# One 8 KB row in place of two 4 KB pieces for the gate and up weights of a mixture of experts

## The chip, the cores and the metric

The kernel runs on one core of a Trainium2 chip. The time is the device time of one execution in microseconds. Three executions of the kernel before took 1182.72, 1188.69 and 1191.87 us (median 1188.69). The profiled execution took 1184.59 us.

## The reference

The kernel computes two small transformer blocks on one sequence of 256 tokens of width 1024, in float32. The first block has a mixer of two kinds of recurrent heads (RWKV-7 and mLSTM), then a mixture of experts. The second block has gated linear attention and window attention, a dense MLP, a pooling mixer, and a second MLP. The change touches only the weights of the mixture of experts:

```
hg  = einsum('sd,edf->sef', xs, w_gate)      # 32 experts, d = 1024, f = 256
hu  = einsum('sd,edf->sef', xs, w_up)
act = silu(hg) * hu * cw                     # cw: 2 of the 32 experts per token
out = einsum('sef,efd->sd', act, w_down)
```

Each expert has a gate, an up and a down matrix of 1 MB (1024 x 256 x 4 bytes), 96 MB in all, and every one of them is read once.

## The kernel before

The mixture of experts runs over twelve items (`ITEMS`). Eight "main" items (m0 to m7) each take a block of four experts (`QE` = 4), with room for 32 tokens per expert. Four "over" items (o0 to o3) take tokens that did not fit. The order is m0 m1 m2 o0 m3 o1 m4 o2 m5 o3 m6 m7, items 0 to 11.

The work of item i on TensorE: `gate_up(i, 0)` and `gate_up(i, 1)` multiply the tokens by the gate and by the up half (64 matmuls each, line 2730, in eight steps k of 128 rows of d; four experts to a step); `scatter(i - 1)` (line 2772) adds the outputs of the item before; `gather` (lines 2709, 2710) picks tokens for the next pair of items; `turn` (2739, 2741) transposes; `down(i)` (line 2757) multiplies by the down weights in two halves f of 16 matmuls each. Where an over item is near, `gate_up(i + 1, 0)` stands before `down(i)` and `gate_up(i + 1, 1)` behind it. So the order from m3 on is: down f1 of a main item, gate_up(over, up half), scatter, gather, turn, gate_up(next main, gate half), down(over), gate_up(next main, up half), scatter, turn, gate_up(next over, gate half), down(main).

The weights and their buffers:

- A half (gate or up of one item, 4 MB) has number n = 2i + half and one of three homes, n mod 3: two in `ring`, the third in four areas of `arena` (`third_gu`). A home is filled again when TensorE has finished half n - 3: the semaphore `t_gu` counts the halves done.
- Down weights (4 MB per item) have one buffer, `down_w`, in two halves f. Each is filled again when `t_dn` says that the same half of the item before is done.
- Main items are loaded from SyncE's queue (SP) in `sp_moe`, strictly in this order for each main item: gate, up, down f0, down f1, each behind its wait. Halves come from `main_half_in` (lines 631 and 634), down weights from `down_in` (line 621, rows of 4 KB).
- Over items are loaded by GpSimd (POOL) with indirect gathers in the order gate, up, down, four gathers each (`over_half_in`, line 643, and `over_down_in`, line 652). A row index past the end is skipped, and with these inputs the gathers move next to nothing. They still issue 128 rows each, and TensorE waits for all four (`half_landed`, `down_landed`).

`half_landed` is the wait of TensorE for a half. Partition p holds rows 8p to 8p + 7 of d of each expert, which lie together in memory: 8 KB. Before, the half came in two pieces r of 4 KB per partition and expert (r = 0 has k 0 to 3, r = 1 has k 4 to 7), and `gate_up` waited for piece r at k = 4r. In the `ring` homes a piece is one transfer of 2 MB; in the third home it is four of 512 KB.

Of the 16 main halves, numbers 0 and 1 are loaded before the items begin. The other 14 are numbers 2 to 5 (m1, m2), 8 and 9 (m3), 12 and 13 (m4), 16 and 17 (m5), 20 to 23 (m6, m7). Numbers 2, 5, 8, 17, 20 and 23 live in the third home.

Of the kernel before, what the change touches and what calls it, by code (L numbers as in the profile page):

```python
# [20 lines left out]
P = 128  # L21
D = 1024
# [12 lines left out]
SLOT = 2048  # L35
# [3 lines left out]
QE = 4  # L39
# [8 lines left out]
HOMES = 3  # L48
FILLS = {2 * i + half: sum(1 for n in range((2 * i + half) % HOMES, 2 * i + half, HOMES) if ITEMS[n // 2][0] == "main")
         for i in range(NI) for half in range(2)}  # L50
# [64 lines left out]
def program(nc, A, out):  # L115
    ctx = ExitStack()
    with ctx:
# [3 lines left out]
        def sem(name):  # L121
            return ctx.enter_context(nc.semaphore(name))
# [22 lines left out]
        def area(kb, words):  # L145
            return arena[:, int(kb * KB):int(kb * KB) + words]
# [65 lines left out]
        t = {s: sem("t_" + s) for s in "n w m r i o q e bn bg bs bo l0 pn pp l1".split()}  # L212
# [63 lines left out]
        third_gu = (0, 8, 40, 16)  # L276
        gu_w = ring[:, :, :].rearrange("p (c e) n -> p c e n", c=2)
# [71 lines left out]
        moe_in = ring_in[0:6]  # L349
        over_in = [sem(f"over_in{i}") for i in range(3)]  # L350
        third_in = [sem(f"third_in{i}") for i in range(2)]
# [271 lines left out]
        def main_half_in(sp, i, half):  # L623
            q, n = ITEMS[i][1], 2 * i + half
            s_ = n % HOMES if i else half
            if n >= HOMES:
                sp.wait_ge(t_gu, n - HOMES + 1)
            w = A[("moe_w_gate", "moe_w_up")[half]][0][QE * q:QE * q + QE].rearrange("e (p r t) n -> p e r (t n)", p=P, r=2)
            for r in range(2):
                if s_ < 2:  # L630
                    sp.dma_start(gu_w[:, s_, :, D * r:D * r + D], w[:, :, r, :]).then_inc(moe_in[2 * s_ + r], 16)
                else:
                    for b in range(QE):
                        sp.dma_start(area(third_gu[b] + 4 * r, D), w[:, b, r, :]).then_inc(third_in[r], 16)  # L634

        def over_half_in(pool, i, half):
            o, n = ITEMS[i][1], 2 * i + half
# [15 lines left out]
                                        in_offset=bass.IndirectOffsetOnAxis(ap=pick_i[:, QE * o + b:QE * o + b + 1], axis=0),  # L653
                                        bounds_check=NE * P - 1, oob_is_err=False).then_inc(over_in[2], 16)

        def half_landed(pe, i, half, r):
            kind, o = ITEMS[i]
            n = 2 * i + half
            if kind == "over":
                pe.wait_ge(over_in[half], 16 * QE * (o + 1))  # L660
            elif n % HOMES < 2:
                c = 2 * (n % HOMES) + r
                pe.wait_ge(moe_in[c], len(range(c, len(stream), RING)) * 16 + 16 * (FILLS[n] + 1))
            else:
                pe.wait_ge(third_in[r], 16 * QE * (FILLS[n] + 1))

        def down_landed(pe, i, f):
            kind, n = ITEMS[i]
# [14 lines left out]
        def sp_moe(sp):  # L683
            sp.wait_ge(v["e"], STEP["e.rk"])
            for i in range(1, NI):
                kind, q = ITEMS[i]
                if kind == "main":
                    for half in range(2):
                        main_half_in(sp, i, half)
                    for f in range(2):  # L690
                        sp.wait_ge(t_dn, 2 * i - 1 + f)
                        down_in(sp, q, f)
            sp.wait_ge(t_gather, 2 * NI)
            sp.dma_start(nrm_b, A["final_norm_w"].rearrange("(o n) -> o n", o=1).to_broadcast([P, D])).then_inc(nrm_in, 16)

        def sp_tail(sp):
# [20 lines left out]

            sp.wait_ge(v["y"], STEP["y.done1"])
            main_half_in(sp, 0, 1)
            sp.wait_ge(g["y"], STEP["y.free"])  # L720
            sp.dma_start(w_rt[:, :, 0:32], A["moe_w_router"][0].rearrange("(p t) n -> p t n", t=8)).then_inc(rt_in, 16)
# [12 lines left out]
            for n in (19, 20, 21):  # L734
                gv_chunk(sp, n)
            sp.wait_ge(t_out, 4)
            main_half_in(sp, 0, 0)
            for n in (22, 23):
                gv_chunk(sp, n)
# [1574 lines left out]
        def _(pe):  # L2314
# [29 lines left out]
            c = Counter(pe, t["w"])  # L2344
# [117 lines left out]
            c = Counter(pe, t["r"])  # L2462
# [53 lines left out]
            c = Counter(pe, t["i"])  # L2516
# [108 lines left out]
            c = Counter(pe, t["o"])  # L2625
# [17 lines left out]
            for j in range(4):  # L2643
# [6 lines left out]
                for k in range(KT):  # L2650
                    w = ring[:, k // 2, :].rearrange("p (t n) -> p t n", t=2)[:, k % 2, 512 * (j % 2):512 * (j % 2) + 512]
# [10 lines left out]
            c = Counter(pe, t["e"])  # L2662
# [51 lines left out]
            def gate_up(i, half):  # L2714
                if i == 0:
                    pe.wait_ge(a_gv, 5)
                elif i == 1:
                    pe.wait_ge(v_fin, 1 + FIN[2, 0])
                elif half == 0:
                    pe.wait_ge(v_turn, 3 * i - 3)  # L2720
                home = (2 * i + half) % HOMES
                for k in range(KT):
                    if k % 4 == 0:
                        half_landed(pe, i, half, k // 4)
                        pe.wait_ge(a_hg, 2 * (i // 2) + k // 4 + 1)
                        pe.wait_ge(v_hg, 2 * (i // 2) + k // 4 + 1)
                    for j in range(QE):
                        rows = slice(CAPQ * j, CAPQ * j + CAPQ)
                        w = gu_w[:, home, j, :] if home < 2 else area(third_gu[j], SLOT)
                        ins = nc.tensor.matmul(ps[rows, 4 + i % 2, FE * half:FE * half + FE],  # L2730
                                               hT[:, k, P * (i % 2) + CAPQ * j:P * (i % 2) + CAPQ * j + CAPQ],
                                               w[:, FE * k:FE * k + FE], start=k == 0, stop=k == KT - 1, skip_group_check=True)
                ins.then_inc(t_gu, 1)
# [56 lines left out]
            for i, (kind, _) in enumerate(ITEMS):  # L2790
                ahead = i < NI - 1 and "over" in (kind, ITEMS[i + 1][0])
                both_next = i % 2 and i < NI - 1
                if i == 0 or "over" not in (kind, ITEMS[i - 1][0]):
                    gate_up(i, 0)
                    gate_up(i, 1)
                if i:
                    scatter(i - 1)
                if both_next:
                    gather(i // 2 + 1, 0)
                turn(i)  # L2800
                if both_next:
                    gather(i // 2 + 1, 1)
                if i == 0:
                    gv_columns(3, ps[:, 5, 0:8])
                    gv_columns(4, ps[:, 5, 8:16]).then_inc(t_fin, 1)
                    for h in range(2):
                        gv_gate(2, h, h)
                    for h in range(2):
                        gv_gate(5, h, 2 + h)
                if ahead:  # L2810
                    gate_up(i + 1, 0)
                down(i)
                if ahead:
                    gate_up(i + 1, 1)
# [30 lines left out]
            c = Counter(pe, t["bg"])  # L2845
# [63 lines left out]
            c = Counter(pe, t["bs"])  # L2909
            pe.wait_ge(a["bp"], STEP["bp.a"])  # L2910
            for j in range(6):
                hs = range(4 * j, 4 * j + 4) if j < 2 else range(2 * (j - 2), 2 * (j - 2) + 2)
                n = P if j < 2 else 2 * P
                if bs_bank[j] == 5:
                    pe.wait_ge(v_fin, 1 + FIN[1, 0])
                for i, h in enumerate(hs):
                    q = slice(0, P) if j < 2 else slice(P, 2 * P)
# [29 lines left out]
            for j in range(6):  # L2947
                if j % 2 == 0:
                    pe.wait_ge(a["bs"], STEP[f"bs.exp{j // 2}"])
                for i in range(4):  # L2950
                    n = 4 * j + i
# [34 lines left out]
            c = Counter(pe, t["pp"])  # L2986
# [57 lines left out]
```

## Time and profile before

| what | value |
|---|---|
| profiled execution | 1184.59 us, span of the core 1182.8 us |
| median of three runs | 1188.69 us |
| mixture of experts | about 338 to 594 us of the span |
| TensorE granted clock, mean | 0.923 |
| moved by DMA, whole span | 287.57 MB |
| transfers of line 631 | 20 of 2048 KB (10 halves) |
| transfers of line 634 | 48 of 512 KB (6 halves) |
| transfers of line 621 | 16 of 2048 KB |
| gathers of GpSimd | 48 |

Times in the rows are us from the first instruction. A row of a timeline gives start, duration, engine, line, operation, tiles and count; in brackets stands the idle time before it and what ended it. PE is the matmul side of TensorE. "SPq" is the queue of SyncE, where the duration is that of issuing. A row of landings gives the time from issue to landing of the transfers in it. 0.5 of the granted clock is 1.2 GHz and 1.0 is 2.4 GHz. The DMA share is the mean busy share of the 16 DMA engines.

### The profile page before, as it was taken

The numbers are of one execution on the slowest core, as the hardware profiler recorded it, in microseconds if no ns is written. First come the engines' busy times: TensorE is split into PE (matmuls) and PEld (weight loads), VectorE is DVE, ScalarE is ACT, GpSimd is POOL, SyncE is SP. The second block draws the span as 40 slices with busy tenths as digits, with TensorE's granted clock in tenths as the row PEclk, the third lists the DMA queues.
The fourth block names the chain that finished last, engine by engine and source line by source line (L and its number), as shares of the span: only waits on it lengthen the run. The fifth ranks groups of instructions, "written<-read, shape, count | busy, mean of one in ns | idle before, by whom it ended". The sixth has DMA issues, their size and how long they took to land.

```text
span 1182.8 us, 17506 instructions
## 1 busy us (share of the span) xinstructions
PE 1030.5 (87%) x7244; PEld 767.4 (65%) x7244; DVE 612.6 (52%) x806; ACT 349.3 (30%) x463; POOL 165.1 (14%) x241
## 2 busy tenths in 40 slices
PE   5999967999948789998559988799999878999994
PEld 1689843977425455554238777588888756888883
DVE  0377477555363423332067774766755576634523
ACT  1231034221121111111024133655444226644520
POOL 7302013001110234330030000111111030000000
PEclk9899877988977999999879989899999968999997
DMA  9976748323499999999999630467576282456410
GB/s 333 365 252 228 269 150 326 139 109 140 156 402 397 395 400 390 398 387 389 365 299 378 247 139 4 161 229 286 213 270 223 66 311 71 143 179 231 176 71 36
DMA packets 114104, 287.57 MB, mean 243 GB/s; under 512 B 16414, under 2 KB 42342, under 8 KB 114034
## 3 DMA queue, kind: packets, MB, share of 16 engines
q1 hardware_dynamic: 95538, 247.01, 56.1%
q10 hardware_dynamic: 6544, 25.18, 5.5%
q0 software_dynamic: 11952, 14.38, 4.0%
q8 instruction: 51, 0.84, 0.3%
q14 instruction: 19, 0.16, 0.0%
HBM read 335.79 MB, written 2.62 MB: 286 GB/s over the span
## 4 chain that ended last, share of the span: by engine, by line
PE 69%; DMA 12%; DVE 10%; SPq 3%; ACT 3%; issue 2%; POOL 1%; DVEq 0%; ACTq 0%; POOLq 0%
PE ps L588 31%; DMA arena<-in_moe_w_down_dram 7%; PE ps L2364 6%; PE ps L2730 4%; PE ps L2757 3%; PE ps L2366 2%; PE ps L2652 2%; DMA macc<-in_ada_w_dram 2%; PE ps L2541 2%; DMA ring<-in_ada_w_dram 2%; PE ps L2835 2%; SPq L782 2%; PE ps L2709 1%; SPq L634 1%; PE ps L1249 1%
## 5 line engine op out<-in xcount | busy, mean ns | idle before, releaser
L593 DVE TENSOR_TENSOR ring_parts<-ring,arena_parts 128x2048 fp32r<-128x2048 f32 x68 | 153.4, 2286 | 47.1 <-ACT arena_parts L1137 41.5
L588 PE MATMUL ps<-arena_parts,macc_parts 128*128 128x512 f32 x512 | 165.9, 396 | 0.0
L588 PE MATMUL ps<-arena_parts,gate_parts 128*128 128x512 f32 x288 | 114.6, 398 | 9.6 <-DVE hT_parts L593 9.6
L588 PE MATMUL ps<-ring_parts,gate_parts 128*128 128x512 f32 x288 | 113.5, 394 | 0.0
L588 PE MATMUL ps<-arena_parts,hT_parts 128*128 128x512 f32 x288 | 113.4, 394 | 0.0
L588 PEld LDWEIGHTS ps<-arena_parts,macc_parts 128*128 128x128 f32 x512 | 96.2, 188 | 19.5
L588 PE MATMUL ps<-ring_parts,macc_parts 128*128 128x512 f32 x256 | 99.8, 390 | 0.0
L1137 ACT CAST arena_parts<-ring 128x2048 fp32r<-128x2048 f32 x32 | 60.3, 1908 | 80.3 <-DMA ring<-in_mlp_w_dram 44.5
L2364 PE MATMUL ps<-hT,ring 128*128 128x256 f32 x288 | 69.0, 404 | 1.4 <-DVE hT L560 1.4
L588 PEld LDWEIGHTS ps<-arena_parts,gate_parts 128*128 128x128 f32 x288 | 55.0, 191 | 22.0 <-DVE hT_parts L593 10.6
L2730 PE MATMUL ps<-ring,hT 128*32 128x256 f32 x1024 | 60.4, 388 | 5.8 <-DMA ring<-in_moe_w_gate_dram 3.5
L2364 PEld LDWEIGHTS ps<-hT,ring 128*128 128x128 f32 x288 | 58.6, 205 | 10.3 <-issue 1.4
L481 POOL TENSOR_TENSOR small<-small,nhalf 128x1 f32<-128x1 f32 x14 | 8.0, 575 | 392.9 <-DVE small L515 322.4
L588 PEld LDWEIGHTS ps<-arena_parts,hT_parts 128*128 128x128 f32 x288 | 54.9, 191 | 11.7
L588 PEld LDWEIGHTS ps<-ring_parts,gate_parts 128*128 128x128 f32 x288 | 55.1, 191 | 11.2
L1117 ACT CAST arena_parts<-ring 128x2048 fp32r<-128x2048 f32 x32 | 60.2, 1912 | 6.9 <-DMA ring<-in_mlp_w_dram 6.5
L2073 DVE SCALAR_TENSOR_TENSOR macc_parts<-ps,small,macc_parts 128x512 fp32r<-128x512 f32 x24 | 16.9, 746 | 86.4 <-ACT macc_parts L1482 86.4
L593 DVE TENSOR_TENSOR macc_parts<-ps,macc_parts 128x512 fp32r<-128x512 f32 x32 | 22.1, 690 | 73.3 <-ACT macc_parts L1161 73.3
L2757 PE MATMUL ps<-arena,gate 128*32 128x512 f32 x384 | 46.0, 609 | 13.2 <-DMA arena<-in_moe_w_down_dram 11.9
L2730 PEld LDWEIGHTS ps<-ring,hT 128*32 128x32 f32 x1024 | 33.1, 112 | 33.1 <-issue 9.4
L588 PEld LDWEIGHTS ps<-ring_parts,macc_parts 128*128 128x128 f32 x256 | 48.2, 188 | 9.3
L1482 ACT ACTIVATE macc_parts<-ps,small 128x512 fp32r<-128x512 f32 x24 | 15.2, 684 | 107.2 <-PE ps L2757 107.2
(572 smaller groups left out, 1747.0 us busy)
## 6 DMA issues: line engine op xcount, KB each, us to landing
ring<-in_mlp_w_dram SPq DMA_DIRECT2D x40, 1024.0 KB, 8.0
arena<-in_moe_w_down_dram SPq DMA_DIRECT2D x16, 2048.0 KB, 12.7
ring<-in_ada_w_dram SPq DMA_DIRECT2D x29, 1024.0 KB, 7.9
ring<-in_mlp_w_dram ACTq DMA_DIRECT2D x24, 1024.0 KB, 7.1
ring<-in_moe_w_up_dram SPq DMA_DIRECT2D x10, 2048.0 KB, 18.4
ring<-in_moe_w_gate_dram SPq DMA_DIRECT2D x10, 2048.0 KB, 17.5
arena<-in_ada_w_dram SPq DMA_DIRECT2D x15, 1024.0 KB, 7.1
ring<-in_w_in_dram SPq DMA_DIRECT2D x13, 1024.0 KB, 6.8
```

The costliest lines, as they stand in the source:

```text
L588: ins = nc.tensor.matmul(o, l, r, start=start and i == 0, stop=stop and i == 2, skip_group_check=True)
L593: return eng.tensor_tensor(lo, x, hi.bitcast(F32), ALU.subtract)
L782: sp.dma_start(ring[:, i % RING, :].rearrange("p (t n) -> p t n", t=8), A["attn_w_in_2"][0].rearrange("(t p) n -> p t n", t=8)[:, :, c0:c0 ...
L1117: nc.scalar.copy(mlp_hi[s_], ring[:, s_, :]).then_inc(a_w2, 1)
L1137: nc.scalar.copy(mlp_hi[s_], ring[:, s_, :]).then_inc(a_w1, 1)
L2364: ins = nc.tensor.matmul(o, w[:, k, P * j:P * j + P], hT[:, k, :], start=k == 0, stop=k == KT - 1)
L2366: ins = nc.tensor.matmul(o, hT[:, k, P * j:P * j + P], w[:, k, :], start=k == 0, stop=k == KT - 1)
L2541: return nc.tensor.matmul(o, lhs[rows, gi, hh], rhs[rows, gi, hh], start=True, stop=True)
L2652: ins = nc.tensor.matmul(ps[:, 4 + j, :], hT[:, k, P * (j // 2):P * (j // 2) + P], w, start=k == 0, stop=k == KT - 1)
L2730: ins = nc.tensor.matmul(ps[rows, 4 + i % 2, FE * half:FE * half + FE], hT[:, k, P * (i % 2) + CAPQ * j:P * (i % 2) + CAPQ * j + CAPQ], w[ ...
L2757: ins = nc.tensor.matmul(ps[rows, 6 + h, :], tb[:, P * f + CAPQ * j:P * f + CAPQ * j + CAPQ], down_w[:, j, f, 512 * h:512 * h + 512], star ...
L2835: ins = nc.tensor.matmul(o, w[:, k, P * j:P * j + P], hT[:, k, :], start=k == 0, stop=k == KT - 1)
```

## The change

A main half is loaded with one transfer per home in `ring`, or one per expert in the third home, whose rows are the whole 8 KB per partition and expert. So 20 transfers of line 631 become 10, and 48 of line 634 become 24, with the same bytes in the same places. One semaphore per home is left, and `gate_up` waits for the whole half ahead of its first matmul, where it waited for the second piece at k = 4. The down weights and the gathers of the over items are as before.

```
--- before.py
+++ after.py
@@ -625,13 +625,12 @@
             s_ = n % HOMES if i else half
             if n >= HOMES:
                 sp.wait_ge(t_gu, n - HOMES + 1)
-            w = A[("moe_w_gate", "moe_w_up")[half]][0][QE * q:QE * q + QE].rearrange("e (p r t) n -> p e r (t n)", p=P, r=2)
-            for r in range(2):
-                if s_ < 2:
-                    sp.dma_start(gu_w[:, s_, :, D * r:D * r + D], w[:, :, r, :]).then_inc(moe_in[2 * s_ + r], 16)
-                else:
-                    for b in range(QE):
-                        sp.dma_start(area(third_gu[b] + 4 * r, D), w[:, b, r, :]).then_inc(third_in[r], 16)
+            w = A[("moe_w_gate", "moe_w_up")[half]][0][QE * q:QE * q + QE].rearrange("e (p t) n -> p e (t n)", p=P)
+            if s_ < 2:
+                sp.dma_start(gu_w[:, s_, :, :], w).then_inc(moe_in[2 * s_], 16)
+            else:
+                for b in range(QE):
+                    sp.dma_start(area(third_gu[b], SLOT), w[:, b, :]).then_inc(third_in[0], 16)
 
         def over_half_in(pool, i, half):
             o, n = ITEMS[i][1], 2 * i + half
@@ -653,16 +652,16 @@
                                         in_offset=bass.IndirectOffsetOnAxis(ap=pick_i[:, QE * o + b:QE * o + b + 1], axis=0),
                                         bounds_check=NE * P - 1, oob_is_err=False).then_inc(over_in[2], 16)
 
-        def half_landed(pe, i, half, r):
+        def half_landed(pe, i, half):
             kind, o = ITEMS[i]
             n = 2 * i + half
             if kind == "over":
                 pe.wait_ge(over_in[half], 16 * QE * (o + 1))
             elif n % HOMES < 2:
-                c = 2 * (n % HOMES) + r
+                c = 2 * (n % HOMES)
                 pe.wait_ge(moe_in[c], len(range(c, len(stream), RING)) * 16 + 16 * (FILLS[n] + 1))
             else:
-                pe.wait_ge(third_in[r], 16 * QE * (FILLS[n] + 1))
+                pe.wait_ge(third_in[0], 16 * QE * (FILLS[n] + 1))
 
         def down_landed(pe, i, f):
             kind, n = ITEMS[i]
@@ -2720,8 +2719,9 @@
                     pe.wait_ge(v_turn, 3 * i - 3)
                 home = (2 * i + half) % HOMES
                 for k in range(KT):
+                    if k == 0:
+                        half_landed(pe, i, half)
                     if k % 4 == 0:
-                        half_landed(pe, i, half, k // 4)
                         pe.wait_ge(a_hg, 2 * (i // 2) + k // 4 + 1)
                         pe.wait_ge(v_hg, 2 * (i // 2) + k // 4 + 1)
                     for j in range(QE):
```

## Rows read from the trace of the kernel before

**Rows 1.** The page: busy time of TensorE, and in 40 slices of the span DMA and GB/s.

```profile
PE 1030.5 (87%) x7244; PEld 767.4 (65%) x7244; DVE 612.6 (52%) x806; ACT 349.3 (30%) x463; POOL 165.1 (14%) x241
...
DMA  9976748323499999999999630467576282456410
GB/s 333 365 252 228 269 150 326 139 109 140 156 402 397 395 400 390 398 387 389 365 299 378 247 139 4 161 229 286 213 270 223 66 311 71 143 179 231 176 71 36
```

**Rows 2.** Chain that ended last, 440 to 500 us, by line and two pieces (start, us).

```profile
by line: DMA arena<-in_moe_w_down_dram 41.7%; PE ps L2730 23.5%; PE ps L2757 18.0%; PE ps L2772 5.7%; PE ps L2709 4.7%; PE ps L2710 4.6%; DVE hT L2036 1.7%; issue 0.5%
...
448.57 11.68 DMA arena<-in_moe_w_down_dram
...
480.01 13.31 DMA arena<-in_moe_w_down_dram
```

**Rows 3.** Timeline, SyncE's queue: the down weights' issues.

```profile
446.86 2.08 SPq L621 DMA_DIRECT2D arena<-in_moe_w_down_dram  x2
...
478.29 2.08 SPq L621 DMA_DIRECT2D arena<-in_moe_w_down_dram  x2
...
543.98 2.08 SPq L621 DMA_DIRECT2D arena<-in_moe_w_down_dram  x2
```

**Rows 4.** Stretches: length, five engines' busy time, clock, DMA share, GB/s.

```profile
343.00:378.00 35.00, 24.93 (x208) 17.01 (x209) 18.50 (x56) 4.70 (x9) 0.51 (x1) 0.70 1.03 409
...
446.00:449.00 3.00, 3.00 (x40) 1.06 (x36) 0.00 (x0) 0.42 (x1) 2.39 (x3) 1.00 0.99 312
...
544.00:547.00 3.00, 3.00 (x48) 1.34 (x44) 0.58 (x1) 1.27 (x2) 0.00 (x0) 1.00 0.85 235
608.00:618.00 10.00, 7.97 (x31) 4.15 (x29) 5.08 (x6) 2.41 (x5) 6.55 (x10) 0.83 1.10 348
```

**Rows 5.** Timeline, TensorE, down products (L2757), with idle time before.

```profile
444.89 3.62 PE L2757 MATMUL ps<-arena,gate 128*32 128x512 f32 x32
...
460.29 1.93 PE L2757 MATMUL ps<-arena,gate 128*32 128x512 f32 x16 [0.50 <-DMA arena<-in_moe_w_down_dram]
...
476.33 3.62 PE L2757 MATMUL ps<-arena,gate 128*32 128x512 f32 x32
...
493.36 1.93 PE L2757 MATMUL ps<-arena,gate 128*32 128x512 f32 x16 [1.51 <-DMA arena<-in_moe_w_down_dram]
...
525.98 1.92 PE L2757 MATMUL ps<-arena,gate 128*32 128x512 f32 x16 [1.69 <-DMA arena<-in_moe_w_down_dram]
...
557.30 3.23 PE L2757 MATMUL ps<-arena,gate 128*32 128x512 f32 x16 [3.11 <-DMA arena<-in_moe_w_down_dram]
...
588.76 1.92 PE L2757 MATMUL ps<-arena,gate 128*32 128x512 f32 x16 [3.09 <-DMA arena<-in_moe_w_down_dram]
```

**Rows 6.** Timeline, TensorE, around the whole-half wait.

```profile
387.23 3.66 PE L2730 MATMUL ps<-arena,hT 128*32 128x256 f32 x64 [2.33 <-DVE early L1642]
...
413.24 3.58 PE L2730 MATMUL ps<-arena,hT 128*32 128x256 f32 x32 [3.18 <-DMA arena<-in_moe_w_up_dram]
418.55 1.93 PE L2730 MATMUL ps<-arena,hT 128*32 128x256 f32 x32 [1.72 <-DMA arena<-in_moe_w_up_dram]
...
428.85 1.92 PE L2757 MATMUL ps<-arena,gate 128*32 128x512 f32 x16 [0.57 <-DMA arena<-in_moe_w_down_dram]
...
482.11 1.93 PE L2730 MATMUL ps<-ring,hT 128*32 128x256 f32 x32 [0.44 <-DMA ring<-in_moe_w_up_dram]
```

**Rows 7.** Gathers of o1's down weights (462 to 468 us): first issue, landings.

```profile
463.04 0.99 POOL L652 DMA_INDIRECT arena<-in_moe_w_down_dram,early  x1 [12.26 <-PE ps L2757]
...
DMA to landing us min/median/max: 6.3/6.6/7.0
```

**Rows 8.** Packets by queue, 468 to 474 us (q1 SyncE, q0 GpSimd).

```profile
q1 hardware_dynamic: 587, 2.34, 99.2%
q0 software_dynamic: 551, 0.00, 5.6%
```

**Rows 9.** Landings of the gathers of line 643 issued 508 to 515 us.

```profile
DMA to landing us min/median/max: 4.0/7.1/7.3
```

More of the change, by code:

```diff
@@ L627, in main_half_in @@
                 sp.wait_ge(t_gu, n - HOMES + 1)
[L628 to L634, printed above, removed]
+            w = A[("moe_w_gate", "moe_w_up")[half]][0][QE * q:QE * q + QE].rearrange("e (p t) n -> p e (t n)", p=P)
+            if s_ < 2:
+                sp.dma_start(gu_w[:, s_, :, :], w).then_inc(moe_in[2 * s_], 16)
+            else:
+                for b in range(QE):
+                    sp.dma_start(area(third_gu[b], SLOT), w[:, b, :]).then_inc(third_in[0], 16)
         def over_half_in(pool, i, half):
@@ L654, in over_down_in, with half_landed @@
                                         bounds_check=NE * P - 1, oob_is_err=False).then_inc(over_in[2], 16)
-        def half_landed(pe, i, half, r):
+        def half_landed(pe, i, half):
             kind, o = ITEMS[i]
@@ L661, in half_landed @@
             elif n % HOMES < 2:
-                c = 2 * (n % HOMES) + r
+                c = 2 * (n % HOMES)
                 pe.wait_ge(moe_in[c], len(range(c, len(stream), RING)) * 16 + 16 * (FILLS[n] + 1))
             else:
-                pe.wait_ge(third_in[r], 16 * QE * (FILLS[n] + 1))
+                pe.wait_ge(third_in[0], 16 * QE * (FILLS[n] + 1))
         def down_landed(pe, i, f):
@@ L2722, in gate_up @@
                 for k in range(KT):
+                    if k == 0:
+                        half_landed(pe, i, half)
                     if k % 4 == 0:
-                        half_landed(pe, i, half, k // 4)
                         pe.wait_ge(a_hg, 2 * (i // 2) + k // 4 + 1)
```

## The prediction

> **What bounds the kernel now.** I read the page first: DMA is full in slices 12 to 20 of 40, the mixture of experts, at 387 to 402 GB/s [rows 1]. This looks as if loading set the pace, so that faster rows would be worth their whole saving. The chain says less. From 440 to 500 us 41.7% of it is DMA, and all of that is down weights, whose rows don't change; 55.8% is TensorE [rows 2]. The two long pieces are the last half of the down weights of m3 and m4. The queue shows why: SyncE issues these loads at 446.86, 478.29 and 543.98 us, when TensorE has finished a down half of the over item before [rows 3], and just there DMA runs short: 312 GB/s at 446 to 449, 235 at 544 to 547, against 409 in a full stretch [rows 4]. The gate and up halves queued earlier have run out. From m3 on the stage is a loop: the down weights of a main item land at L (460.29, 493.36, 525.98, 557.30 [rows 5]); TensorE works through the over item and releases the buffer at T; the next down weights take T to the next L. L to T is 18.0 us (478.29 - 460.29, and the same from 525.98 to 543.98), and T to L is 13.4 (446.86 to 460.29) or 13.3 [rows 3, 5]; from T = 478.29 it is 15.1, since some queue was left. The steps between the L are 31.4, 33.1, 32.6 and 31.3 us, 31.5 to the end and 31.4 from 428.85 [rows 5, 6]. Only from 387 to 429 us and from 547 to 588 us is loading itself the bound.
>
> **Part 1: faster rows.** Transfers of 4 KB rows run at 409 GB/s; those of line 782, at 608 to 618 us, have rows of 1 KB (256 columns of 4 bytes) and run at 348 [rows 4]. With 16 engines this is 160.2 ns a row and 47.1 ns, so 37.7 ns for each KB and 9.4 ns a row. By the same line 8 KB takes 311.0 ns, which is 421 GB/s. No row shows 8 KB rows on this queue; the ends are 320.4 (rows cut at 4 KB again, no gain; a loss has no row that would price it) and 301.6 (both fixed parts gone, twice the gain). I take 311, which is the line through the two rows. A half is 4.194 MB: 10.26 us becomes 9.95, 0.31 less; 14 halves save 4.3 us, and 30 fewer transfers with one completion entry per engine at most 0.3. On the path lie only the two loading-bound stretches with two halves each: numbers 4, 5 before 428.85 (0.6) and 22, 23 before 588.76 (0.6). In the loop it drains a queue that is empty anyway, and of the 15.1 us behind 478.29 some goes. Halves 0 and 1 land long before their use.
>
> The Trainium skill ("DMA: Bandwidth & Descriptors", "Why small descriptors are slow") puts the cost of a packet at about 3 cycles beside 32-byte beats; by it 4 KB rows would pay 2.3% and 8 KB rows 1.2%, a saving of 1.6 us over the 14 halves where the rows say 4.3.
>
> **Part 2: one wait for the whole half.** SyncE issues fewer transfers; it costs nothing and gives nothing, since its next step waits for TensorE. TensorE no longer starts on piece 0. Where the half has landed before, nothing changes. Number 5 is late: its pieces were used at 413.24 and 418.55 us, after waits of 3.18 and 1.72 [rows 6]. Now all of it waits until 418.55 - 0.6 = 417.9. Before, 1.9 us of work was left then and ended at 420.4. Now 64 matmuls are left, after some 6 us of idling; after 3.18 us of idling 32 of them took 3.58 us, the next 32 took 1.93 [rows 6], so 5.5 us: they end at 423.4, 3.0 us later. TensorE had 0.57 us of slack at 428.85 [rows 6], so L there moves by +2.4 us, to 431.3. At full speed it would be 3.7 us and +0.5. Behind these matmuls wait scatter, turn, the gate half of o0, and SyncE's load of number 8; that one still has queue ahead of it. Number 13 waited 0.44 us for its second piece [rows 6]; it would cost about 1 us of the 1.51 us of slack at 493.36 [rows 5], and less when TensorE comes later. Number 23 moves the up half of m7 by about 3 us at the end, where the slack is 3.09 [rows 5]. So part 2 gives +2.4 at the first place and about 0 elsewhere.
>
> **Part 3: the gathers of the over items.** They aren't edited, but they share the 16 engines with the longer rows. From 468 to 474 us the engines passed 587 packets of SyncE's queue and 551 of GpSimd's [rows 8]. One gather is 128 rows and 16 completions, nine per engine; they move nothing, yet each waits its turn behind a 4 KB row. On a nearly empty queue a gather lands in 4.0 us [rows 9], on a full one in 6.3 to 7.0 [rows 7]. With one turn for one row, nine packets need 9 x 160 = 1.44 us now and 9 x 311 = 2.8 us behind 8 KB rows. The down gathers of o1 are first issued at 463.04 us, while numbers 12 and 13 are in the queue. The first would land after 6.3 + 1.4 = 7.7 us, the fourth after 7.7 + 3 x 2.8 = 16.1, at 479.1. TensorE wants them at 476.33 [rows 5], which is 13.3 us after the first issue. So it waits 2.8 us, and T moves by that. The distance of 13.3 us is the same for o0 (444.89 [rows 5]) and, in the loop, for o2 and o3. Below: if the engines let several small packets pass in a turn, nothing is lost. Above: if the other delay of the full queue (6.3 - 4.0 - 1.4 = 0.9 us) doubles too, 3.7 us.
>
> What covers them now is slack: 6.3 + 3 x 1.44 = 10.6 us for the four against the 13.3. No other work hides the rest. Gate and up gathers of over items are wanted later and are not on the path.
>
> **The sum**, as L of each item. First place +2.4 (431.3). For o0 the queued halves 8 and 9 run out at about 447.5 (L of 428.85, less 0.6, less 1.9 for landing as an estimate out of the 13.4 - 10.3 us that issue and landing take together, plus two halves of 9.95, plus 1.1 for 108 packets of gathers at 5.6% of 6 us for 34 [rows 8]) or a little before, after which the gathers pass freely and land by about 448.8; wanted at 431.3 + 16.0 = 447.3, so 1.5 us. L of m3 = 431.3 + 18.0 + 1.5 + 13.4 = 464.2, +3.9. Then each step is 18.0 + 2.8 + 13.4 = 34.2 for 33.1, 32.6 and 31.3: +5.0, +6.6, +9.5. The step to the end loses 0.4 in net (0.6 saved by halves 22 and 23, little lost in part 2): **+9.1 us**. The profiled execution, 1184.59 (its span and 1.8), becomes 1193.7. It lies 4.1 under the median of 1188.69, so I forecast 1188.69 + 9.1 = 1197.8, say **1198**.
>
> One cost is left out of it. TensorE idled 2.33 us before 387.23 and went on at the full clock (64 matmuls in 3.66), but after 3.11 us at 557.30 its 16 matmuls took 3.23 us for 1.92 [rows 5, 6]. A wait of 2.8 lies between. If the clock falls at each over item, T moves by 1.3 us more, at up to four items: +5, 1203.
>
> **The rivals.** (a) The small packets don't wait for one row each, or the rows are still cut at 4 KB. Then part 3 is nothing: +2.4 at 431.3 stays, the slack in the loop takes part of it back (the 15.1 us behind 478.29 shrink), the end gives 0.6: between -1 and +3, 1190. For it: no row shows a long row beside the gathers. Against: 551 to 587, and gathers that follow one another land later. The skill (same page, "Queues, rings and completion order") says that an engine drains a whole packet, typically 9 to 17 descriptors, from one ring before it switches; by that a gather's nine descriptors would pass in one turn and this rival holds. The near one-to-one count speaks against it. Chance 0.32.
>
> (b) Faster: loading is the bound throughout, as the page suggests, and the waits are hidden. Then 4.3 us are saved: 1184.4. For it: DMA share of 0.99 even at 446 to 449. Against: the dips, and the chain. It is the case on the other side; it decides if L to L in the loop follows the rows' time, that is if the queue is never empty at T. Chance 0.13.
>
> (c) The forecast with the clock falling at the over items: 1203, chance 0.2. (d) Worse: each gather needs more than a turn per packet, above 3.7 us of wait, or halves 21 and 22 become late too: 1206 and more, chance 0.05. The forecast itself: 0.3.
>
> **Range and chances.** A change of under 1% (1176.8 to 1200.6) can't be told from none here. The range takes in (b) at 1184, (a), the forecast and (c) to 1206. The forecast, (a) and (b) are within 1%; (c), (d) and the upper edge of the forecast are slower: 0.3. Faster by over 1% has no mechanism: 0.03. The likeliest case's own range is 1194 to 1203.
>
> **What would show it.** The packets of SyncE's queue fall by 8,192 (16 halves x 512 rows); if they don't, the rows are cut at 4 KB. A full stretch of gate and up at 421 GB/s shows part 1. Part 2: one wait before the up half of m2, 64 matmuls in 5.5 us, L near 431. Part 3: GpSimd's gathers landing after 8 to 13 us instead of 6 to 9, and a new wait of TensorE on them before the 32 down matmuls of o1, o2 and o3, about 2.8 us each; L to T of 20.8 where it was 18.0. If L to T stays at 18.0, part 3 is wrong and the time falls back to (a).

## The result and the profile after

The change makes the kernel slower, by a little over 1%: 1198.38 us (median of 16 runs, 1193.68 to 1207.06) against 1184.27 us (16 runs, 1179.33 to 1194.08). The ratio is 1.0114, with a 95% interval of 1.009 to 1.0139, so 13.5 us (the two medians lie 14.1 us apart). The profiled execution took 1201.32 us.

The page first (slices of the span, and SyncE's queue with packets, MB and share):

```profile
DMA  9967658324599999888989812447766281446510
GB/s 333 366 237 249 242 186 303 118 109 161 185 414 359 414 387 354 327 331 325 418 277 367 333 53 112 158 156 291 254 227 238 78 332 50 161 155 230 193 70 36
...
q1 hardware_dynamic: 86802, 247.01, 54.9%
```

The mixture of experts no longer keeps DMA full. Slices 15 to 19 (of 40) moved 387, 354, 327, 331 and 325 GB/s, where before they had 400, 390, 398, 387 and 389 [rows 1]. SyncE's queue passed 8736 packets fewer than the 95538 before: 8192 rows and 34 x 16 completions. So the rows really are 8 KB. And they are faster. The same seven microseconds, full of transfers of half 2, in the kernel before and then after (stretch, length, busy times, clock, DMA share, GB/s):

```profile
363.00:370.00 7.00, 7.00 (x97) 5.12 (x100) 3.13 (x6) 2.30 (x3) 0.00 (x0) 0.83 1.03 410
```

```profile
363.00:370.00 7.00, 7.00 (x98) 5.14 (x100) 3.13 (x6) 2.31 (x3) 0.00 (x0) 0.85 1.02 425
```

Where the time went is seen in the chain of waits from 440 to 500 us of the kernel after, the stretch of [rows 2]:

```profile
by line: DMA arena<-in_moe_w_down_dram,early 39.3%; PE ps L2757 20.1%; DMA arena<-in_moe_w_down_dram 19.1%; PE ps L2730 8.8%; issue 6.4%; PE ps L2772 3.4%; POOL arena L651 2.5%; PE ps L2739 0.4%; PE ps L2741 0.4%; POOLq L651 0.1%; POOLq L64
```

The largest part wasn't in the chain at all before: `in_moe_w_down_dram,early` are GpSimd's gathers of the over items' down weights, which move next to nothing. TensorE's timeline has four new waits, one ahead of the down products of each over item (o0 to o3; idle time and its releaser in brackets):

```profile
450.32 3.64 PE L2757 MATMUL ps<-arena,gate 128*32 128x512 f32 x32 [1.62 <-DMA arena<-in_moe_w_down_dram,early]
...
465.51 1.92 PE L2757 MATMUL ps<-arena,gate 128*32 128x512 f32 x16 [0.27 <-DMA arena<-in_moe_w_down_dram]
...
485.79 6.41 PE L2757 MATMUL ps<-arena,gate 128*32 128x512 f32 x32 [4.08 <-DMA arena<-in_moe_w_down_dram,early]
...
522.38 5.19 PE L2757 MATMUL ps<-arena,gate 128*32 128x512 f32 x32 [2.90 <-DMA arena<-in_moe_w_down_dram,early]
...
539.08 1.49 PE L2757 MATMUL ps<-arena,gate 128*32 128x512 f32 x12 [0.25 <-DMA arena<-in_moe_w_down_dram]
...
559.28 5.34 PE L2757 MATMUL ps<-arena,gate 128*32 128x512 f32 x32 [3.98 <-DMA arena<-in_moe_w_down_dram,early]
```

They are 12.6 us of idling in all, and behind the three long ones the 32 products took 6.41, 5.19 and 5.34 us where [rows 5] has 3.62. The waits for the down weights of m3 and m5 (0.27 and 0.25) have shrunk from 0.50 and 1.69 [rows 5], and m4 has none where it had 1.51. SyncE's queue follows TensorE:

```profile
452.29 2.08 SPq L621 DMA_DIRECT2D arena<-in_moe_w_down_dram  x2
...
489.49 3.15 SPq L621 DMA_DIRECT2D arena<-in_moe_w_down_dram  x2
525.92 2.10 SPq L621 DMA_DIRECT2D arena<-in_moe_w_down_dram  x2
562.61 2.43 SPq L621 DMA_DIRECT2D arena<-in_moe_w_down_dram  x2
```

These are the T of the loop. They are 37.2, 36.4 and 36.7 us apart; before, the same four issues took 97.1 us from the first to the last [rows 3], now 110.3. With 8 KB rows the queue has run out well before each T. From 484 to 490 us it moved 59 GB/s:

```profile
484.00:490.00 6.00, 4.21 (x20) 1.13 (x24) 0.00 (x0) 0.00 (x0) 2.80 (x3) 0.55 0.25 59
```

And this is how the two queues meet. Packets of SyncE (q1) and GpSimd (q0) from 478 to 484 us, then the time to landing of o1's four down gathers, issued at 468.26 to 472.63 us:

```profile
q1 hardware_dynamic: 302, 2.47, 99.6%
q0 software_dynamic: 302, 0.00, 3.2%
...
DMA to landing us min/median/max: 7.5/11.1/13.0
```

Exactly one for one, and half as many turns in six microseconds as before (587 and 551 [rows 8]), because each turn now holds a row of 8 KB. The fourth gather landed at 472.63 + 13.0 = 485.6 us, 17.4 us after the first issue; TensorE was ready at 481.7.

Equal counts alone would also fit engines that take nine packets of one queue and then nine of the other. The times of the single packets decide it. In these six microseconds a packet of SyncE took 315 ns (median) and one of GpSimd 9 ns, and each begins as another ends, so that they can be followed engine by engine. Where they are, GpSimd's packets nearly always come singly between two rows (251 of 276 stretches, none longer than three).

### The profile page after: what moved, and what is told of

Same layout as the page of the kernel before. It is cut to its first block, busy times and chain, and to the rows that moved or that the text cites. A ratio compares the mean times of both kernels' runs of the same rounds, so it can differ in the third digit from the quotient of the medians.

```text
span 1199.6 us, 17472 instructions
## 1 busy us (share of the span) xinstructions
PE 1037.1 (86%) x7244; PEld 770.8 (64%) x7244; DVE 612.9 (51%) x806; ACT 349.3 (29%) x463; POOL 164.8 (14%) x241
## 4 chain that ended last, share of the span: by engine, by line
PE 65%; DMA 15%; DVE 10%; issue 3%; SPq 3%; ACT 3%; POOL 1%; DVEq 0%; POOLq 0%; ACTq 0%
PE ps L588 30%; PE ps L2363 6%; DMA arena<-in_moe_w_up_dram 4%; DMA arena<-in_moe_w_down_dram,early 4%; PE ps L2757 3%; PE ps L2730 3%; PE ps L2365 2%; PE ps L2651 2%; DMA macc<-in_ada_w_dram 2%; DMA arena<-in_moe_w_down_dram 2%; PE ps L2540 2%; DMA ring<-in_ada_w_dram 2%; PE ps L2835 2%; SPq L781 2%; PE ps L1248 1%
## 5 line engine op out<-in xcount | busy, mean ns | idle before, releaser
L588 PEld LDWEIGHTS ps<-arena_parts,gate_parts 128*128 128x128 f32 x288 | 55.0, 191 | 22.5 <-DVE hT_parts L593 11.1
L2757 PE MATMUL ps<-arena,gate 128*32 128x512 f32 x384 | 51.5, 676 | 18.5 <-DMA arena<-in_moe_w_down_dram,early 12.6
L588 PEld LDWEIGHTS ps<-ring_parts,macc_parts 128*128 128x128 f32 x256 | 48.2, 188 | 9.3
```

The source lines that it names most:

```text
L588: ins = nc.tensor.matmul(o, l, r, start=start and i == 0, stop=stop and i == 2, skip_group_check=True)
L2757: ins = nc.tensor.matmul(ps[rows, 6 + h, :], tb[:, P * f + CAPQ * j:P * f + CAPQ * j + CAPQ], down_w[:, j, f, 512 * h:512 * h + 512], star ...
```

## The experiments

e1 to e4, e7 and e8 are built from the kernel before, e5, e6, e9 and e11 from the changed one; "before" is run beside each on the same chip, and each ratio is against those runs. It is an estimate with its 95% interval, and can differ by some thousandths from the quotient of two medians. All edits are in `main_half_in` and its waits unless said.

**Each part alone.** The first four give each half its own form by a table `MODE` (8 KB rows in one transfer, or two 4 KB pieces) and a set `WHOLE` of halves for which TensorE waits for both pieces ahead of k = 0.

e1_whole_wait: only the wait changes.

```
+ if k == 0 and n_ in WHOLE and MODE.get(n_) != "8k" and ITEMS[i][0] == "main":
+     half_landed(pe, i, half, 1)          # WHOLE = set(range(24)), MODE = {}
```

> Part 2 alone: two 4 KB pieces per half as before, but TensorE waits for both ahead of the first matmul. Theory (the whole-half wait costs only at the up half of m2): that half is used 1.7 us or more after its second piece's old start, its 64 matmuls take about 5.5 us, the down weights of m2 are used 2.4 to 3 us later, and part of that is taken back by slack in the loop; L to T stays at 18.0 us, the time rises by 1 to 3 us. Rival (the whole-half wait is the main cost, at every main item): +8 us or more, with a wait before each up half. Second rival (nothing is lost by it at all): 0.

Measured: 1186.87 us, ratio 1.0006 (0.9973 to 1.0038). The up half of m2 behaves nearly as foreseen:

```profile
414.67 5.89 PE L2748 MATMUL ps<-arena,hT 128*32 128x256 f32 x64 [4.78 <-issue]
```

One wait and 64 matmuls in 5.89 us, where [rows 6] has 3.58 and 1.93. The first rival (8 us or more) falls, and the issues of the down weights from the first over item to the last are as far apart as before (446.15 to 543.24 us, 97.1 us both times). The theory's 1 to 3 us and the second rival's zero can't be told apart: the interval reaches from -3 to +4.5 us, and the trace doesn't settle it, since this execution reached m1 4.5 us earlier than the one before (382.68 for 387.23).

e2_long_away: `MODE` has 8 KB for halves 0 to 5, 22 and 23, `WHOLE` for all.

> 8 KB rows only in the halves that are not in the queue beside the down gathers (numbers 0 to 5, 22, 23); numbers 8, 9, 12, 13, 16, 17, 20, 21 keep 4 KB pieces, but TensorE waits for the whole half everywhere. Theory (the longer turns behind 8 KB rows are the main cost): the down gathers land after 6.3 to 8 us again, no wait on them before the down products of the over items, and the time is 0 to 3 us above before. Rival (8 KB rows or fewer, larger transfers cost wherever they are, or the wait for the whole half does): at least half of the 14 us of the change remains.

Measured: 1184.54 us, ratio 0.9985 (0.995 to 1.002). The gathers of o1's down weights land after 6.6 us (median) as before, and the products behind them run without a wait:

```profile
476.66 3.62 PE L2775 MATMUL ps<-arena,gate 128*32 128x512 f32 x32
...
DMA to landing us min/median/max: 6.3/6.6/7.0
```

8 KB rows and large transfers away from the down gathers, with the whole-half wait everywhere, cost nothing that the time shows.

e3_long_beside: the reverse.

```
+ MODE = {n: "8k" for n in (8, 9, 12, 13, 16, 17, 20, 21)}
+ WHOLE = set()
```

> The reverse: 8 KB rows only in numbers 8, 9, 12, 13, 16, 17, 20, 21, the halves queued beside the gathers of the over items; numbers 0 to 5, 22 and 23 keep two 4 KB pieces and two waits. Theory (turns): TensorE waits about 3 to 4 us for the down gathers of o0, o1, o2 and o3, SyncE's and GpSimd's packets pass one to one, and the time is 9 to 14 us above before, nearly all of the change. Rival (an engine drains a whole packet of 9 to 17 descriptors before it switches, so gathers don't care for the row): 0 to -2 us.

Measured: 1203.21 us, ratio 1.0149 (1.0083 to 1.0215). The whole loss of the change is here. TensorE's waits from 400 to 620 us (sum, times, longest):

```profile
PE ps L2775 <- DMA arena<-in_moe_w_down_dram,early: 13.2, 4, 4.0
```

The rival, by which gathers don't care for the row, falls.

e4_long_m4: 8 KB rows in 12 and 13 alone.

> 8 KB rows only in numbers 12 and 13 (gate and up of m4), all else as before. Theory (turns): only the down gathers of o1, issued while 12 and 13 are in the queue, land late, the fourth after about 13 us instead of 7; TensorE waits 3 to 4 us for them and runs its next 16 to 32 matmuls at half the clock; o0, o2 and o3 see no wait. The queue left at the next load takes 1 to 2 us of it back: the time rises by 2 to 5 us. Rival (the cost is not local to the gathers but comes from the transfers' size or the waits for halves): below 1.5 us, no wait on gathers.

Measured: 1187.55 us, ratio 1.0028 (0.9985 to 1.0071), not to be told from before by the time. The trace decides it. The down products of o0, o1, o2, o3 and, between, of m4:

```profile
443.15 3.62 PE L2775 MATMUL ps<-arena,gate 128*32 128x512 f32 x32
...
478.64 3.64 PE L2775 MATMUL ps<-arena,gate 128*32 128x512 f32 x32 [3.84 <-DMA arena<-in_moe_w_down_dram,early]
...
495.17 1.92 PE L2775 MATMUL ps<-arena,gate 128*32 128x512 f32 x16 [1.64 <-DMA arena<-in_moe_w_down_dram]
...
511.20 3.62 PE L2775 MATMUL ps<-arena,gate 128*32 128x512 f32 x32
...
542.93 3.62 PE L2775 MATMUL ps<-arena,gate 128*32 128x512 f32 x32
```

One wait, at o1, of 3.84 us. The step between the down weights of m3 and m4 grew from 33.1 [rows 5] to 36.6 us (458.58 to 495.17), and no other did. The cost goes where the long rows go. One part of the expectation failed: the 32 products behind this wait took 3.64 us, at full clock, not half.

**Gathers taken away.** In both runs `over_half_in` and `over_down_in` keep only their waits, and the waits of TensorE on gathers are gone. Left out: the over items' weights, so tokens that did not fit are computed with old ones.

> Leaves out the 48 gathers of the over items (GpSimd keeps its waits, TensorE doesn't wait for them and reads old weights there), 4 KB pieces as before. It is the base for the next run. Theory: the gathers' packets took about 1 us of the engines per pair of items and nobody waited for them, so 0 to 3 us below before. Rival (they hold something up before too): more than 5 us below.

> The same without gathers, with 8 KB rows and one wait for the whole half everywhere, as the change has them. Theory (the loss of the change needs the gathers): within 3 us of the run without gathers and with 4 KB pieces, so 0 to 3 us below before. Rival (8 KB rows, or one large transfer, or the whole-half wait cost by themselves): 8 us or more above the run with 4 KB pieces and no gathers.

Measured: 1187.23 us with 4 KB pieces, ratio 1.0007 (0.9977 to 1.0036), and 1186.2 us with 8 KB rows, 1.0006 (0.998 to 1.0032). Without the gathers the whole change, long rows and whole-half waits, makes no difference that can be measured. And before the change the gathers cost nothing measurable either: 4 KB rows kept them hidden. The first run's expected gain of up to 3 us is not seen.

**The other direction.** e8_rows_2k gives the halves beside the gathers 2 KB rows.

```
+ return [(0, 0, D // 2), (0, D // 2, D // 2), (1, D, D // 2), (1, D + D // 2, D // 2)]
+ # (semaphore, first column, columns): four transfers per home, for 8, 9, 12, 13, 16, 17, 20, 21
```

> Shorter rows beside the gathers: numbers 8, 9, 12, 13, 16, 17, 20 and 21 come in pieces with 2 KB rows (twice the transfers), two waits per half as before. Theory (a gather's packet waits for one row of the other queue): a turn takes about 85 ns, less than the 144 ns in which GpSimd brings a packet per engine, so the gathers land after 5 to 6.5 us, SyncE's queue passes well over one packet for each of GpSimd's (about 1.7), and no wait on gathers is seen. The rows themselves are slower (about 1.2 us for two halves by the rates of 1 and 4 KB rows), in a loop that loads nearly all the time: 1 to 6 us above before. Rival (landing does not depend on the row): gathers land after 6.3 to 8 us as before.

Measured: 1188.4 us, ratio 1.0035 (1.0005 to 1.0065). Packets from 466 to 472 us, and landings of o1's down gathers:

```profile
q1 hardware_dynamic: 1113, 2.21, 101.5%
q0 software_dynamic: 613, 0.00, 6.7%
...
DMA to landing us min/median/max: 5.9/6.0/6.5
```

1.8 packets of SyncE for one of GpSimd: a turn takes some 86 ns (6 us on 16 engines for 1113), so nine take less than the 1.3 us between two issues of GpSimd, and its gathers no longer pile up; no wait for them is seen. o1's gathers land after at most 6.5, 7.0 and 13.0 us with rows of 2, 4 and 8 KB. The price is the slower rows (2.21 MB in 6 us, where 4 KB rows had 2.34 [rows 8]): number 13's second piece is waited for 2.12 us at 482.13 us, where it was 0.44 [rows 6].

**A version from this.** e7_long_where_free has 8 KB rows in 0 to 4 and 22.

> A version drawn from the first runs: 8 KB rows only in numbers 0 to 4 and 22, where no down gather is in the queue and TensorE comes after the whole half has landed; two 4 KB pieces and two waits everywhere else. Theory: numbers 4 and 22 shorten the loading-bound stretches by 0.3 us each, so 0 to 1 us below before, too little to tell from it. Rival (faster rows are worth their whole saving): 2 us or more below.

Measured: 1184.48 us, ratio 0.9994 (0.9966 to 1.0023). It can't be told from before (the interval is too wide to exclude the rival's 2 us), and no version tried here is shown to be faster than the kernel before.

**The clock behind the wait.** The forecast left open whether TensorE's clock falls. e9 fills the wait of the changed kernel with matmuls, in `down(i)` ahead of its loop over f.

```
+ if ITEMS[i] in (("over", 1), ("over", 2), ("over", 3)):
+     for _ in range(48):                  # 6 in e11
+         nc.tensor.matmul(ps[0:32, 6, 0:256], tb[:, 0:32], hT[:, 0, :], start=True, stop=True)
```

> The change as it is, with 48 more matmuls of 32 x 256 ahead of the down products of o1, o2 and o3, where TensorE waits 2.9 to 4.1 us for the gathers; their output is overwritten. They take about 2.6 us, so TensorE is idle for at most 1.5 us there. Theory (the wait also costs the clock behind it, as the forecast left open): the 32 down products of o1, o2 and o3 take 3.6 us instead of 5.1 to 6.4, each next load is issued 1.3 us or more sooner, and the time is 3 to 7 us below the change. Rival (those products are slow for another reason, such as the weights' arrival): they stay at 5 us or more and the time is that of the change.

> The change itself beside the run before, as the base on the same chip: 12 to 15 us above before, with waits for the gathers of o0 to o3 of 12 to 13 us in all.

e9 was a miss: 1255.55 us, ratio 1.0588 (1.0547 to 1.0629). The expectation took a matmul at 54 ns, the spacing of the 64 in `gate_up`. That was wrong twice. The trace has two records for each of these float32 matmuls: the 48 of the program stand there as 96, and the "64 matmuls" of a half and the "16" of a down half, wherever this text counts them, are 32 and 8 of the program. So the spacing in `gate_up` is 114 ns (3.66 us for 32). And there four in a row write different rows of the output, while here all 48 write the same, and one takes 430 ns; that this is the reason for the longer time was not tested. The 48 took 20.7 us:

```profile
478.65 20.67 PE L2754 MATMUL ps<-hT,gate 128*32 128x256 f32 x95
```

The change beside it took 1201.89 us, 1.0137 (1.0078 to 1.0196), 16 us above before where 12 to 15 were expected, with waits of 2.13, 4.06, 2.99 and 3.84 us (13.0 in all). Six matmuls fit into the wait:

> The run before with 6 more matmuls in place of 48: one of them took 0.43 us (48 took 20.7), so six take 2.6 us, less than the wait for the gathers of o1, o2 and o3 in the change. Theory (the clock falls behind a wait of about 3 us or more, as at 557.30 us of the kernel before): TensorE idles for at most 1.5 us there, the 32 down products of o1, o2 and o3 take 3.6 us each, and the time is 2 to 7 us below the change, so 8 to 12 us above before. Rival (the slow products have another cause): 5 us or more each, time as the change.

Measured: 1197.6 us, ratio 1.0095 (1.0054 to 1.0135). The products of o1, o2, o3:

```profile
483.45 3.64 PE L2760 MATMUL ps<-arena,gate 128*32 128x512 f32 x32 [1.30 <-DMA arena<-in_moe_w_down_dram,early]
...
518.73 3.64 PE L2760 MATMUL ps<-arena,gate 128*32 128x512 f32 x32 [0.32 <-DMA arena<-in_moe_w_down_dram,early]
...
554.26 3.64 PE L2760 MATMUL ps<-arena,gate 128*32 128x512 f32 x32 [0.72 <-DMA arena<-in_moe_w_down_dram,early]
```

All three are back at full speed, with nothing changed but the idling before them, and the granted clock of the slow stretch at o1 was 0.55 (484 to 490 us, above): the slow products came from the clock. The four issues of `in_moe_w_down_dram` from 450.10 to 556.25 us now take 106.2 us against 110.3 in the change and 111.1 in its second profile (449.92 to 561.04), so the clock's share there is some 4 to 5 us. In the run times it shows as 1.0095 against 1.0114 and 1.0137, whose intervals overlap, so by time alone it is not shown.

## Why the prediction was right, and where it was not

The forecast of 1198 us was met, and the mechanism put on record as part 3 is the one that was found. But the agreement to the microsecond is luck: two errors of 4.4 us took each other out. The forecast was +9.1 us on a base of 1188.69; the base measured over 16 runs is 1184.27, and the change costs 13.5. What came true is case (c), the forecast with the clock falling, worth about +14. The first condition of case (d) was met too, since two waits were longer than 3.7 us (4.08 and 3.98), but not its time of 1206 and more.

The stretches show where the sum was off. Differences to before in us, T being the issues of the down weights of m3, m4, m5 and m6:

| stretch | forecast | first profile | second profile (e10) |
|---|---|---|---|
| gate half of m1 (387.23 before) to the first T | +3.9 | +3.8, of it 1.7 clock at m1 | +3.6 |
| first T to fourth T (97.1 before) | +5.5 | +13.2 | +14.0 |
| fourth T to the last scatter (592.16 before) | -0.4 | -0.6 | +0.4 |

So the error is in the loop. Of the 7.7 us that its three steps cost more than forecast in the first profile, 2.6 are longer waits (4.08, 2.90 and 3.98 for three times 2.8) and 4.7 the clock behind them (1.7, 1.6 and 1.4).

**What bounds the kernel.** Right. The loop from m3 on was not bound by loading: in e6, where it had rows 3.7% faster in a full stretch (410 to 425 GB/s) and no gathers, the four T took 96.3 us, and with 4 KB pieces (e5) 95.3.

**Part 1, faster rows.** The line through 1 and 4 KB rows gave 421 GB/s; 425 was measured in seven full microseconds, 413 to 417 beside gathers. Right in kind and nearly in size. The first profile of the change agrees with the 0.6 us for the end (47.6 us from the fourth T for 48.2), the second does not (48.6), and no run time can show it.

**Part 2, the whole-half wait.** The 64 matmuls of the late half were put at 5.5 us and took 5.49 in the change:

```profile
419.39 5.49 PE L2730 MATMUL ps<-arena,hT 128*32 128x256 f32 x64 [6.08 <-DMA arena<-in_moe_w_up_dram]
```

The +2.4 us that it was to add at the first place came out smaller. In the second profile and in e11 the stretch up to the first T grew by 3.6 us, of which the wait for the gathers is 2.1, so 1.5 are left; in e2, which has no such wait, it grew by 1.25. The run times can't tell this from nothing (e1).

**Part 3, the gathers.** Right in place and sign. o0's wait was put at 1.5 us and was 1.62. The others were put at 2.8, with 3.7 as the upper end, and were 4.08, 2.90 and 3.98. The turns themselves were well sized: a row of 8 KB took 315 ns and the small packet behind it 9, nine times that is 2.9 us for 2.8, and the third and the fourth gather of o1 each landed 2.9 us behind the one before. But the second landed 4.1 us behind the first. The packets of all four passed every 2.9 us (the 144th, 288th, 432nd and 576th began at 475.06, 477.96, 480.83 and 483.70), so the lag is in the landing, 0.7 us behind the last packet at the first gather and 1.9 at the others. Why is not settled; before, too, the four took 11.1 us at o0 and o1, not the 10.6 of the sum, and 12.1 to 12.2 at o2 and o3. The delay of the first (7.5 us for 7.7 forecast) shows that the rest of the full queue's delay did not double.

**The clock.** This was the term left out of the sum, and it was the larger error. A wait of 2.8 us was said to lie between a case that kept the clock and one that lost it. All three waits of 2.9 to 4.1 us lost it: the first half of the down products, behind which the next load waits, took about 1.7 us more at o1 (485.79 to the issue at 489.49, for 476.33 to 478.29 before). With 18.0 + 4.1 + 1.7 the step from L to T of o1 is 23.8; measured are 24.0 (465.51 to 489.49), for the 20.8 forecast. But the length of the idling does not decide it alone, and the prediction's own rows could have said so: behind 3.09 us at 588.76 the products took 1.92 us, at full clock, and behind 3.11 us at 557.30 they took 3.23 [rows 5]. e4 kept the clock behind 3.84 us, while in e3 it fell at o0 behind 2.19:

```profile
447.91 5.34 PE L2775 MATMUL ps<-arena,gate 128*32 128x512 f32 x32 [2.19 <-DMA arena<-in_moe_w_down_dram,early]
```

And the same 2.33 us of idling ahead of the gate half of m1, which kept the full clock before [rows 6], lost it in the first profile after:

```profile
388.88 5.35 PE L2730 MATMUL ps<-arena,hT 128*32 128x256 f32 x64 [2.33 <-DVE early L1641]
```

That and slower work before it put this execution 3.3 us behind by 394 us, ahead of any over item; it is no effect of the change that the runs show.

**Slips in the reading.** Slice 20 of [rows 1] has 365 GB/s, so the full slices are 12 to 19; TensorE's pieces in [rows 2] add up to 56.5%; the transfers became 34 fewer over all 16 halves (32 over the 14), not 30. The step from T to L is 13.4 only where the queue had run out: before, it was 15.1 behind 478.29 and 14.6 behind the issue for m5 at 511.36 (to 525.98). None of them changes the account.

**The rivals.** (a), that small packets pass freely, fell: 302 to 302 packets with 8 KB rows, 587 to 551 with 4 KB, and single turns in the packets' times. By the Trainium skill ("DMA: Bandwidth & Descriptors", "Queues, rings and completion order") an engine goes round between its queues and takes a whole packet from one before it switches, typically 9 to 17 descriptors. The traces agree with the going round; they show turns of one row, not of 9 or more. By the same rule SyncE's rows too would pass 9 to 17 at a time, so it would not have made the gathers free, as the prediction had it. (b), loading as the bound throughout, fell with e6: 8 KB rows without the gathers should have been 4.3 us faster, and the interval ends at -2.4.

## What to carry to other kernels

Longer rows raise the rate of a full queue a little (here 3.7% from 4 to 8 KB), but here each small packet of the other queue waited behind one of them, so that the latency of the small transfers grew with the row length of the large ones. Before lengthening rows, look for many-row transfers of another queue (gathers, skipped rows too) that have little slack, and use long rows only where none is in flight. In a loop where TensorE's work behind a wait releases the next load, put the fall of its clock into the sum, not beside it: it came behind nine of the ten waits of 2.9 to 4.1 us for gathers that no other matmuls filled.

## What the runs showed of the hardware

- Two queues with work took turns on the DMA engines one packet each: 302 and 302 packets in 6 us with rows of 8 KB (one row 315 ns, one small packet 9), 587 and 551 with 4 KB. With 2 KB the small packets no longer piled up (1113 and 613).
- A gather that moves nothing still passes 128 row packets and 16 completions (6912 packets for the 48). It landed after 2.1 to 3.8 us where SyncE's queue was running out (those of line 642 issued at 482 to 487 us) and after 7.5 to 13.0 us behind 8 KB rows.
- An 8 KB row was one packet of SyncE's queue; a full stretch ran at 425 GB/s against 410.
- After idling 2.9 to 4.1 us TensorE's next 32 products took 5.1 to 6.6 us instead of 3.6 in nine of ten cases (the change twice, e3); in e4 they took 3.64 behind 3.84 us. With six matmuls in the gap they took 3.64. After 2.33 us both were seen, 3.66 and 5.35 us for 64 matmuls.
- A float32 matmul of 32 columns of weights and 256 of data stands in the trace as two records. It took 0.43 us where all write the same rows of the output, and 32 of them (64 records) took 3.66 us where four follow on different rows.
